# A hybrid decoder layer on eight cores: the row loads and squares of half of the 32 state-only tiles placed in the last sixteen tile steps, the other half one in an attention slot

## The chip, the cores and the metric

The kernel runs on the 8 cores of one Trainium2 chip. Each core has a matrix engine (TensorE, PE in the profile), a vector engine (VectorE, DVE), a scalar engine (ScalarE, ACT), GpSimd (POOL) and SyncE (SP), which here only issues transfers; 16 DMA engines move data between HBM and on-chip memory. Each engine works through its own queue in order, and waits are on semaphores. The metric is the device time of the slowest core in microseconds; lower is better.

## The reference, cut to what matters

One layer: a combined projection of the normalised rows into queries, keys, values and the input `u` of a state space model; attention over a window of 128 with 8 query heads; the state space model; an output projection; a convolutional feed-forward network; a last norm.

```python
def rms_norm(x, g):
    y = xf * lax.rsqrt(jnp.mean(xf * xf, axis=-1, keepdims=True) + NORM_EPS)
    return y * g
...
hn = rms_norm(h, ln1_g[i])
proj = hn @ w_in[i] + b_in[i]      # q, k, v, and u = proj[..., Q_COLS + 2 * KV_COLS:]
attn = sliding_window_gqa(q, k, v, sinks[i])
y = gelu(s5_ssm(u, ...))           # states over the whole sequence
```

x is (2, 8192, 1024) float32. The change touches only the first stages: the sum of squares of each row of x (the mean in `rms_norm`), and the order in which rows are loaded for it.

## The kernel before, in words

Each core makes 2,048 rows of the output. For these it needs attention over its own rows and 128 before them, but the state of the state space model over all rows of its sequence up to its own. So it projects `u` for 64 tiles of 128 rows (`NT = 64`), those of rows before the sequence's start being zero.

**Tiles 0 to 23** (`t < ND`) are normalised on the chip: SyncE loads the rows (`xload(t)`, line 1638, 512 KB into one of three buffers `xt`), ScalarE squares them with a sum (`square(t)`, line 866) and makes the reciprocal root from it with Ln and Exp (`root`, line 877), VectorE multiplies (`norm`, line 1134, into `hnb`), TensorE transposes, ScalarE copies the transposed rows to `hnT` (`turned`, line 885), TensorE projects (`project_u`, line 567).

**Tiles 24 to 63** come already transposed from HBM (`xc`, 256 KB each, issued by GpSimd, `channels`, line 1546). TensorE projects them as they are, and VectorE multiplies by the reciprocal root when it takes `u` out of PSUM (`u_out`, line 1139). Their rows are still loaded and squared, but for that one number for each row alone: the other output of the square goes to `hnb[0]` and is never read. Tiles 32 to 63 feed the state and nothing else; they are the state-only tiles.

The order of work on all engines follows one list, `PLAN`, made by `order()` (line 426), which each engine walks through and takes its own part from. It has 32 **tile steps** and then 18 **attention slots**.

In tile step i, ScalarE squares tile i + 2, makes its root, copies the transposed tile i (up to 23), and then copies the query, key and value products of the step's jobs (`queries`, `value_rows`); the jobs are the query, key and value projections of the tiles 8 to 15 steps back, from step 8 on. VectorE normalises tile i + 1, takes out `u`, does the rotary products (`rope`), and in steps 12 to 20 and 25 to 31 also small operations for the matrices of the state space model (`params`). TensorE transposes tile i, projects `u` of tile i - 1, transposes finished blocks of `u` (`blocks`, `turn_u`) and does the jobs; the rotation's second half (`partners`, line 610) needs ScalarE's copy of the product and follows the next job. In step 24 ScalarE also computes the exponentials and sines (`trig`).

In attention slot a TensorE does the scores of block a, the transposes and value products of block a - 1, `u` of two state-only tiles, one transposed block, and up to slot 12 a transposed piece of the state matrices (`turned weight`) that GpSimd makes (`weight`, three operations a slot). VectorE finds the maxima (`maxima`), masks (`ptb`), takes out `u` twice, copies a block and divides. ScalarE does eight exponentials (`expo`), copies the piece (`LB`), squares and copies the attention rows, and then, at the slot's `tile` entry, squares two state-only tiles and makes their roots in one pair of operations. A slot's scores need the exponentials of the slot before.

SyncE's queue holds the row loads in the order of the tiles. Load t waits until the buffer's last user has let go:

```python
def xload(t):
    s = t % 3
    if t >= 3:
        e.wait_ge(*at("hn" if t - 3 < ND else "sq", t - 3))
    e.dma_start(out=xt[s], in_=xw[8 * WIN[t // 8] + t % 8]).then_inc(*up(f"x_in{s}", t, 16))
```

so that up to tile 23 a buffer is free only when VectorE has normalised its tile, and from 24 on as soon as ScalarE has squared it.

Of the kernel before, what the change touches and what calls it, by code (L numbers as in the profile page):

```python
# [14 lines left out]
AF = mybir.ActivationFunctionType  # L15
ALU = mybir.AluOpType
# [6 lines left out]
G = 32  # L23
# [49 lines left out]
NT = 64  # L73
NJ = 257
NA = 32
ND = 24
WIN = (5, 6, 7, 4, 3, 2, 1, 0)


def build_program(known):  # L80
# [6 lines left out]
    xw = din("xw", [NT, 128, D])  # L87
# [24 lines left out]
    cs1_d = din("cs1", [128, G * 16])  # L112
    cs2_d = din("cs2", [128, G * 16])
# [18 lines left out]
    ps = [psum[:, i, :] for i in range(8)]  # L132
# [4 lines left out]
    def at(name, event):  # L137
        return sem[name], cnt.of(name, event)
# [4 lines left out]
    def up(name, event, by=1):  # L143
        return sem[name], cnt.up(name, event, by)
# [4 lines left out]
    def f32(name, n):  # L149
        t = nc.alloc_sbuf_tensor_at(name, [128, n], F32, offset=base + 4 * top[0])  # L150
        top[0] += (n + 7) // 8 * 8
        return t[:]

    def bf(name, n):
        t = nc.alloc_sbuf_tensor_at(name, [128, n], BF, offset=base + 4 * top[0])
        top[0] += (n // 2 + 7) // 8 * 8
        return t[:]
# [48 lines left out]
    xt = [f32(f"xt{i}", 1024) for i in range(3)]  # L206
    hnb = [bf(f"hnb{i}", 1024) for i in range(3)]
    ub = [bf(f"ub{i}", 8 * 512).rearrange("p (g t c) -> p g t c", g=G, t=8) for i in range(2)]
    sst_ = f32("sst", 16)
    sst = [sst_[:, 2 * i:2 * i + 2] for i in range(8)]  # L210
    R_T = top[0]
    def hx(t):
        return hnT[1 if t < NA else 0].rearrange("p c t b -> p (c t b)")[:, t % 8 * 1024:(t % 8 + 1) * 1024]
# [15 lines left out]
    def block(c, k):  # L229
        top[0] = R_Z + (c * 3 + k) * 1024  # L230
# [9 lines left out]
            pr[nm] = f32("p_" + nm, G)  # L240
    block(0, 1)
    bs1, bs2 = (f32(nm, 512).rearrange("p (g c) -> p g c", g=G) for nm in ["bs1_s", "bs2_s"])
    block(1, 1)
    an9, ki9, rad9 = (f32(nm, G * 9).rearrange("p (g t) -> p g t", g=G) for nm in ["an9", "ki9", "rad9"])
    block(2, 1)
# [32 lines left out]
    cs1, cs2 = (f32(nm, 512).rearrange("p (g c) -> p g c", g=G) for nm in ["cs1_s", "cs2_s"])  # L278
# [144 lines left out]

    def order():
        turned = []
        for i in range(NA):
            s, t = divmod(i, 8)
            yield "tile", i  # L430
            if 0 < i <= ND:
                yield "u", i - 1
            if s > 0 and 1 <= t < 5:
                yield "blocks", 4 * (s - 1) + t - 1
            if s > 0 and t == 5 and WIN[s - 1] == 5:
                yield "edge", 0
            js = jobs(WIN[s - 1]) if s > 0 else []
            a, b = (max(0, 2 * t - 8), max(0, 2 * t - 6)) if s == 1 else (t, t + 1)
            for j in js[len(js) * a // 8:len(js) * b // 8]:
                yield "job", (WIN[s - 1],) + j  # L440
                if turned:
                    yield "partner", turned.pop()
                if j[0] == "r":
                    yield "cosines", (WIN[s - 1],) + j
                    turned.append((WIN[s - 1],) + j)
            if i == 11:
                yield "step", "dt"
            if ND < i:
                yield "u", i - 1
            if 12 <= i < 21:  # L450
                yield "params", 0
            if i == ND:
                yield "step", "trig"
            if i > ND:
                yield "params", 1
                yield "params", 1
        assert not turned
        yield "u", NA - 1
        for a in range(18):
            if a < 17:  # L460
                yield "scores", a
                yield "max", a
            if a > 0:
                yield "turned rows", a - 1
                yield "u", 30 + 2 * a
            if a < 12:
                yield "weight", a
            if 0 < a <= 12:
                yield "turned weight", a - 1
            if a == 12:  # L470
                yield "keep", 0
            if a > 0:
                yield "blocks", 11 + a
            if a == 17:
                yield "blocks", 29
            if a > 0:
                yield "values", a - 1
            if 0 < a < 17:
                yield "u", 31 + 2 * a
            if a > 0:  # L480
                yield "rows", a - 1
            if a < 16:
                yield "tile", 32 + 2 * a
        for k in (30, 31):
            yield "blocks", k
    PLAN = [p for p in order() if p != ("u", NT)]
    assert sorted(n for step, n in PLAN if step == "u") == list(range(NT))
    assert sorted(n for step, n in PLAN if step == "blocks") == list(range(32))

    def u_bank(t):  # L490
        return 6 + t % 2 if t < NA else 6
# [6 lines left out]
    tp_user = []  # L498
    for step, n in PLAN:
        if step == "tile" and n < ND:  # L500
# [359 lines left out]
    def act(e):  # L860
# [3 lines left out]
        e.wait_ge(*at("warm", "table"))  # L864

        def square(t):
            s = t % 3
            e.wait_ge(*at(f"x_in{s}", t))
            if 3 <= t <= ND:
                e.wait_ge(*at("hn_tp", t - 3))  # L870
            if t >= 8:
                e.wait_ge(*at("u_out", t - 8))
            if t > NA + 2:
                e.wait_ge(*at("sq", t - 1))
            e.activation(hnb[s] if t < ND else hnb[0], xt[s], AF.Square, scale=1.0 / 32, accum_out=sst[t % 8][:, 0:1]).then_inc(*up("sq", t))  # L875

        def root(t, n):
            c = 2 * (t % 8)
            ms, rs = sst_[:, c:c + 2 * n - 1:2], sst_[:, c + 1:c + 2 * n:2]
            e.wait_ge(*at("sq", t + n - 1))  # L880
            e.activation(rs, ms, AF.Ln, bias=epst).then_inc(*up("ln", t))
            e.wait_ge(*at("ln", t))
            e.activation(rs, rs, AF.Exp, scale=-0.5).then_inc(*up("rstd", t))
# [40 lines left out]
        for step, n in PLAN:  # L924
# [6 lines left out]
            if step == "tile" and n < NA:  # L931
                square(n + 2)
                root(n + 2, 1)
                if n < ND:
                    turned(n)
            if step == "tile" and NA <= n < NT - 2:
                square(n + 2)
                square(n + 3)
                root(n + 2, 2)
            if step == "blocks" and z_by(n) == "z_act":  # L940
                e.wait_ge(*at("z_tp", n))
                e.activation(z_place(n), psb[4 + tp_at["z_act", n] % 2].rearrange("p (g b) -> p g b", g=8), AF.Copy).then_inc(*up("z_act", n))
# [171 lines left out]
        for n in range(16):  # L1114
            s = n % 2
# [7 lines left out]
    def dve(e):  # L1123
# [10 lines left out]
        def norm(t):  # L1134
            s = t % 3
            e.wait_ge(*at("rstd", t))
            e.tensor_scalar(hnb[s], xt[s], sst[t % 8][:, 1:2], None, ALU.mult).then_inc(*up("hn", t))

        def u_out(t):
            s = t // 8  # L1140
            e.wait_ge(*at("u_acc", t))
            if t == 0:
                e.wait_ge(*end("bub_in"))
            if s >= 2 and t % 8 == 0:
                e.wait_ge(*at("z_tp", 4 * (s - 2) + 3))
            if t >= ND:
                e.wait_ge(*at("rstd", t if t < NA + 2 else t - t % 2))
                if t in (ND, ND + 8, ND + 24):
                    e.wait_ge(*at("bias_q", WIN[s] // 2))
                e.scalar_tensor_tensor(ub[s % 2][:, :, t % 8, :], ps[u_bank(t)].rearrange("p (g c) -> p g c", g=G), sst[t % 8][:, 1:2],  # L1150
                                       bubf[WIN[s] // 2 % 2].rearrange("p (g c) -> p g c", g=G), ALU.mult, ALU.add).then_inc(*up("u_out", t))
                return
            e.scalar_tensor_tensor(ub[s % 2][:, :, t % 8, :], bub.rearrange("p (g c) -> p g c", g=G), flags[:, WIN[s] // 2:WIN[s] // 2 + 1],
                                   ps[u_bank(t)].rearrange("p (g c) -> p g c", g=G), ALU.mult, ALU.add).then_inc(*up("u_out", t))
# [59 lines left out]
        p = pr  # L1214
# [304 lines left out]
        for n in range(16):  # L1519
            s = n % 2  # L1520
# [113 lines left out]
    def sp(e):  # L1634
        for dst, src in CONSTS[0:3]:
            e.dma_start(out=dst, in_=src).then_inc(*up("consts", "all", 16))

        def xload(t):
            s = t % 3
            if t >= 3:  # L1640
                e.wait_ge(*at("hn" if t - 3 < ND else "sq", t - 3))
            e.dma_start(out=xt[s], in_=xw[8 * WIN[t // 8] + t % 8]).then_inc(*up(f"x_in{s}", t, 16))

        def wload(i):
            ch, s = WCH[i]
# [12 lines left out]
        for t in range(3, NT):  # L1658
            if 4 <= t < 10:
                for i in range(2 * t - 4, min(2 * t - 2, 10)):  # L1660
                    wload(i)
            if t == 10:
                for dst, src in SSM_IN:
                    e.dma_start(out=dst, in_=src).then_inc(*up("consts2", "all", 16))
            if t == NT - 1:
                e.wait_ge(*at("lb_tp", 11))
                for dst, src in ((cs1, cs1_d), (cs2, cs2_d)):
                    e.dma_start(out=dst.rearrange("p g c -> p (g c)"), in_=src).then_inc(*up("cl_in", "all", 16))
            xload(t)
        e.wait_ge(*at("cl", 3))  # L1670
        for r in (0, 64):
            e.dma_start(out=LY2[r:r + 64], in_=CL[64 - r:128 - r, :, 16:144]).then_inc(*up("ly2", "all", 16))
# [236 lines left out]
```

## Time and profile before

| what | us |
|---|---|
| median of 3 runs (1099.46 to 1101.01) | 1100.86 |
| the profiled execution: its time | 1099.85 |
| its span on the slowest core (core 3) | 1098.3 |
| spans of the eight cores | 1087.8 to 1098.3 |
| TensorE busy | 868.1 |
| VectorE busy | 757.7 |
| ScalarE busy | 627.3 |
| GpSimd busy | 414.9 |

The profile is one execution, shown for core 3. What lies around the span is 1.55 us (1099.85 less 1098.3). Busy times of engines overlap, so they don't add up to the span. Row loads run up to 306 us; the tile steps end at about 182 us, the attention slots at about 335 us, and what follows (the state space model, the output projection, the feed-forward network) is not touched. "Idle before, <- releaser" names what ended a wait.

### The profile page before, as it was taken

To read this page: it belongs to the slowest core of one execution; us is meant where nothing else is said; L and a number is where in the kernel's file an instruction comes from. 1 tells how busy PE (TensorE), PEld (TensorE's weight loads), DVE (VectorE), ACT (ScalarE), POOL (GpSimd) and SP (SyncE) were. 2 spreads that over 40 slices of the span, in tenths; PEclk is the share of its full clock that TensorE was granted. 3 is DMA by queue.
4 is the path that set the end of the run, shared out by engine and by line. 5 is a ranking of instruction groups with operands and counts; after the bars stand their busy time and mean duration, and the time that the engine had idled before them with its cause. 6 is when DMAs were issued, how large, how long until landed. Compare 5 with 4: busy or idle time off the path is not lost.

```text
span 1098.3 us, 18840 instructions; the slowest of 8 cores (1087.8 to 1098.3 us)
## 1 busy us (share of the span) xinstructions
PE 868.1 (79%) x5383; PEld 462.4 (42%) x5383; DVE 757.7 (69%) x1273; ACT 627.3 (57%) x1258; POOL 414.9 (38%) x364
## 2 busy tenths in 40 slices
PE   2689986877784243443788799999999999999997
PEld 1355442444443122221333355555555555444443
DVE  3457667778778899982688878888888888433232
ACT  3686653889876576735644566666666666311111
POOL 0503425998206255441400045555555555100000
PEclk9999997899997577656899999999999999999999
DMA  8933571979910442277056433333333332233332
GB/s 219 297 120 118 162 166 38 207 184 204 203 47 2 60 78 58 52 199 230 1 175 208 174 115 116 115 116 116 115 116 116 115 117 77 96 115 115 116 114 77
DMA packets 52020, 139.33 MB, mean 127 GB/s; under 512 B 14840, under 2 KB 19576, under 8 KB 48704
## 3 DMA queue, kind: packets, MB, share of 16 engines
q1 hardware_dynamic: 45424, 125.29, 35.7%
q0 software_dynamic: 6496, 12.85, 7.2%
q8 instruction: 46, 0.75, 0.3%
q14 instruction: 54, 0.44, 0.1%
HBM read 125.97 MB, written 20.99 MB: 134 GB/s over the span
## 4 chain that ended last, share of the span: by engine, by line
PE 65%; DVE 11%; issue 7%; DMA 7%; ACT 5%; SPq 4%; DVEq 0%; POOL 0%; ACTq 0%; POOLq 0%
PE psum L831 28%; PE psum L857 14%; PE psum L575 7%; PE psum L792 3%; PE psum L607 3%; DMA xt<-xw 3%; PE psum L802 3%; DMA gs<-Zp 2%; DVE ptb L1325 2%; PE psum L583 1%; DVE xr L1481 1%; SPq L1676 1%; SPq L1657 1%; ACT hnb L875 1%; PE psum L764 1%
## 5 line engine op out<-in xcount | busy, mean ns | idle before, releaser
L831 PE MATMUL psum<-hn2T,wub 128*128 128x412 bf16 (+1 forms) x1760 | 308.3, 338 | 1.3 <-ACT hn2T L1083 1.3
L831 PEld LDWEIGHTS psum<-hn2T,wub 128*128 128x128 bf16 x1760 | 172.1, 98 | 136.8 <-issue 3.3
L1510 DVE SCALAR_TENSOR_TENSOR accv<-psum,cw_s,accv 128x410 f32<-128x410 f32 (+1 forms) x220 | 140.9, 640 | 52.8 <-ACT accv L1101 52.8
L1627 POOL TENSOR_TENSOR actT<-accg,accv 128x410 bf16<-128x410 f32 (+1 forms) x110 | 116.3, 1058 | 122.9 <-ACT accg L1106 122.9
L857 PE MATMUL psum<-wdb,actT 128*128 128x512 bf16 x704 | 152.1, 379 | 0.0
L575 PE MATMUL psum<-winu,hnT 128*128 128x512 bf16 x512 | 131.0, 403 | 16.6 <-ACT hnT L893 14.8
L1510 DVE SCALAR_TENSOR_TENSOR accg<-psum,cw_s,accg 128x410 f32<-128x410 f32 (+1 forms) x220 | 139.9, 636 | 4.2 <-ACT accg L1101 4.1
L1101 ACT ACTIVATE accv<-psum,cb_s,cw_s 128x410 f32<-128x410 f32 (+1 forms) x110 | 76.5, 696 | 75.2 <-PE psum L831 74.2
L857 PEld LDWEIGHTS psum<-wdb,actT 128*128 128x128 bf16 x704 | 68.9, 98 | 83.0
L1101 ACT ACTIVATE accg<-psum,cb_s,cw_s 128x410 f32<-128x410 f32 (+1 forms) x110 | 76.5, 696 | 30.2 <-PE psum L831 28.3
L1119 ACT ACTIVATE osq<-ob 128x1024 bf16<-128x1024 f32 x16 | 16.9, 1058 | 125.7 <-DVE ob L1527 125.7
L875 ACT ACTIVATE hnb<-xt 128x1024 bf16<-128x1024 f32 x64 | 67.5, 1054 | 29.5 <-DMA xt<-xw 28.1
L1609 POOL CAST wub<-wus 128x2048 bf16<-128x2048 f32 x22 | 41.6, 1892 | 102.0 <-DMA wus<-wup 101.5
L575 PEld LDWEIGHTS psum<-winu,hnT 128*128 128x128 bf16 x512 | 49.2, 102 | 71.9 <-issue 29.3
L1527 DVE TENSOR_TENSOR ob<-psum,hr 128x512 f32<-128x512 f32 x32 | 22.1, 692 | 76.4 <-PE psum L857 74.0
L1596 POOL TENSOR_SCALAR diag<-ident_b,dsk_s 128x128 bf16<-128x128 bf16 x32 | 36.8, 1150 | 73.8 <-PE psum L727 73.5
L919 ACT ACTIVATE pbf<-psum,negm 128x129 bf16<-128x129 f32 x136 | 48.2, 386 | 21.1 <-DVE negm L1198 21.1
L1106 ACT ACTIVATE accg<-accg 128x410 f32<-128x410 f32 (+1 forms) x110 | 59.0, 536 | 1.0 <-DVE accg L1510 1.0
L607 PE MATMUL psum<-hnT,winq 128*128 128x512 bf16 (+2 forms) x240 | 49.3, 351 | 2.3 <-DVE tA L1177 2.2
L792 PE MATMUL psum<-woutb,qT 128*128 128x512 bf16 (+1 forms) x136 | 36.4, 393 | 14.6 <-DVE xr L1481 14.6
L1563 POOL TENSOR_TENSOR qT<-tA,tB 128x512 bf16<-128x512 f32 (+1 forms) x20 | 22.1, 1105 | 58.7 <-DVE tB L1175 58.7
L723 PE MATMUL psum<-P,CL 128*128 128x257 bf16 x32 | 10.5, 327 | 42.0 <-DVE P L1433 37.7
(242 smaller groups left out, 1496.2 us busy)
## 6 DMA issues: line engine op xcount, KB each, us to landing
xt<-xw SPq DMA_DIRECT2D x64, 512.0 KB, 5.1
wus<-wup SPq DMA_DIRECT2D x22, 1024.0 KB, 6.2
wds<-wdown SPq DMA_DIRECT2D x22, 512.0 KB, 4.0
hnT<-xc POOLq DMA_DIRECT2D x40, 256.0 KB, 7.1
xr<-xo SPq DMA_DIRECT2D x16, 512.0 KB, 4.0
hs<-xr SPq DMA_DIRECT2D x16, 512.0 KB, 2.7
hr<-hs SPq DMA_DIRECT2D x16, 512.0 KB, 4.1
out<-ob SPq DMA_DIRECT2D x16, 512.0 KB, 2.9
```

The lines of the kernel that those rows point to most:

```text
L575: ins = e.matmul(ps[u_bank(t)], h[:, dc, t % 8, :] if t < ND else hx(t)[:, dc * 128:(dc + 1) * 128], winu[:, dc, :], start=(dc == 0), stop ...
L607: ins = e.matmul(o[:, 0:num], winq[:, dc, n * 128:(n + 1) * 128], cols(hn, dc), start=(dc == 0), stop=(dc == 7))
L792: ins = e.matmul(ps[4 + 2 * hf][0:r, :], qTt[:, f, t0 + 120:t0 + 120 + r], woutb[:, f, hf * 512:(hf + 1) * 512], start=(f == 0), stop=(f = ...
L831: ins = e.matmul(ps[(2 * k + gv) % 8][:, 0:n + 2], wgt[:, dc, gv * 128:(gv + 1) * 128], hn2T[:, dc, t0:t0 + n + 2], start=(dc == 0), stop= ...
L857: ins = e.matmul(ps[b], actT[:, f, n * 128:(n + 1) * 128], wdb[:, f, hf * 512:(hf + 1) * 512], start=(f == 0), stop=(f == NFC - 1))
L875: e.activation(hnb[s] if t < ND else hnb[0], xt[s], AF.Square, scale=1.0 / 32, accum_out=sst[t % 8][:, 0:1]).then_inc(*up("sq", t))
L919: e.activation(pbf[n % 2][:, h, 0:129], ps[h // 2][:, h % 2 * 256:h % 2 * 256 + 129], AF.Exp, bias=negm[:, h:h + 1], accum_out=rsum[n % 2] ...
L1101: e.activation(acc[k % 3][:, 0:n], ps[(2 * k + gv) % 8][:, 2:n + 2], AF.Identity, bias=cb[:, ch:ch + 1], scale=cw3[:, ch, 2:3]).then_inc(* ...
L1106: e.activation(a, a, AF.Silu).then_inc(*up("silu", k))
L1510: e.scalar_tensor_tensor(a, ps[(2 * k + gv) % 8][:, 1 - i:n + 1 - i], cw3[:, ch, 1 - i:2 - i], a, ALU.mult, ALU.add).then_inc(*up("tap", ( ...
L1609: e.tensor_copy(wub[fc % 2] if fc else wub0, wus if fc else wus0).then_inc(*up("wu", fc))
L1627: e.tensor_tensor(actT[:, fc, t0:t0 + n], accg[k % 3][:, 0:n], accv[k % 3][:, 0:n], ALU.mult).then_inc(*up("act_out", k))
```

## The change

The 30 squares of tiles 34 to 63 leave the `tile` entries of the attention slots, where they stood two in a slot (slots 0 to 14), and become entries `extra` of the plan. Sixteen of them (tiles 34 to 49) stand one at the end of each of the tile steps 16 to 31; fourteen (50 to 63) stand one in each of the slots 0 to 13. The row loads follow the same order (`XSEQ`), still through three buffers, so that in the steps 16 to 31 two tiles are loaded in a step. The roots of tiles 34 to 49 are made by one pair of operations on 16 columns at slot 0, those of the others in pairs in every second slot. The unread output of the squares 24 to 49 goes to a scrap tile `junk`. The load of `cs1` and `cs2` moves behind the last row load.

```diff
+    late = f32("late", 2 * NT - 2 * NA).rearrange("p (t k) -> p t k", k=2)
+
+    def stat(t):
+        return sst[t % 8] if t < NA + 2 else late[:, t - NA, :]
...
+    block(3, 1)
+    junk = bf("sq_junk", 1024)
...
+    def extra(i):
+
+        return (NA + 2 + i - 16,) if i >= 16 else ()
...
+            for t in extra(i):
+                yield "extra", t
...
             if a < 16:
                 yield "tile", 32 + 2 * a
+            if a < 14:
+                yield "extra", NA + 18 + a
...
+    XSEQ = [0, 1] + [n + 2 * (step == "tile") for step, n in PLAN if step == "tile" and n < NA or step == "extra"]
+    assert sorted(XSEQ) == list(range(NT))
+    X_AT = {t: i for i, t in enumerate(XSEQ)}
+    to_junk = [t for t in XSEQ if t >= ND]
+    JUNK_BEFORE = dict(zip(to_junk[1:], to_junk))
...
         def square(t):
-            s = t % 3
-            e.wait_ge(*at(f"x_in{s}", t))
-            if 3 <= t <= ND:
+            e.wait_ge(*at(f"x_in{X_AT[t] % 3}", t))
+            if 3 <= t < ND:
                 e.wait_ge(*at("hn_tp", t - 3))
-            if t >= 8:
+            if 8 <= t < NA + 2:
                 e.wait_ge(*at("u_out", t - 8))
-            if t > NA + 2:
-                e.wait_ge(*at("sq", t - 1))
-            e.activation(hnb[s] if t < ND else hnb[0], xt[s], AF.Square, scale=1.0 / 32, accum_out=sst[t % 8][:, 0:1]).then_inc(*up("sq", t))
+            if t in JUNK_BEFORE:
+                e.wait_ge(*at("sq", JUNK_BEFORE[t]))
+            e.activation(hnb[t % 3] if t < ND else junk if t < NA + 18 else hnb[0], xt[X_AT[t] % 3], AF.Square, scale=1.0 / 32, accum_out=stat(t)[:, 0:1]).then_inc(*up("sq", t))
...
-            if step == "tile" and NA <= n < NT - 2:
-                square(n + 2)
-                square(n + 3)
-                root(n + 2, 2)
+            if step == "extra":
+                square(n)
+                if n > NA + 18 and n % 2:
+                    root(n - 1, 2)
+            if step == "scores" and n == 0:
+                root(NA + 2, 16)
...
-                e.wait_ge(*at("rstd", t if t < NA + 2 else t - t % 2))
+                e.wait_ge(*at("rstd", t - t % 2 if t >= NA + 18 else min(t, NA + 2)))
...
-        def xload(t):
-            s = t % 3
-            if t >= 3:
-                e.wait_ge(*at("hn" if t - 3 < ND else "sq", t - 3))
-            e.dma_start(out=xt[s], in_=xw[8 * WIN[t // 8] + t % 8]).then_inc(*up(f"x_in{s}", t, 16))
+        def xload(i):
+            t = XSEQ[i]
+            if i >= 3:
+                e.wait_ge(*at("hn" if XSEQ[i - 3] < ND else "sq", XSEQ[i - 3]))
+            e.dma_start(out=xt[i % 3], in_=xw[8 * WIN[t // 8] + t % 8]).then_inc(*up(f"x_in{i % 3}", t, 16))
...
-            if t == NT - 1:
-                e.wait_ge(*at("lb_tp", 11))
-                for dst, src in ((cs1, cs1_d), (cs2, cs2_d)):
-                    e.dma_start(out=dst.rearrange("p g c -> p (g c)"), in_=src).then_inc(*up("cl_in", "all", 16))
             xload(t)
+        e.wait_ge(*at("lb_tp", 11))
+        for dst, src in ((cs1, cs1_d), (cs2, cs2_d)):
+            e.dma_start(out=dst.rearrange("p g c -> p (g c)"), in_=src).then_inc(*up("cl_in", "all", 16))
```

## Rows read from the trace of the kernel before

**Rows 1.** Cores: span, and mean granted clock as a share of full.
```profile
core 3: 1098.3 us, clock 0.915
core 4: 1096.3 us, clock 0.910
```

**Rows 2.** Windows by stage, core 3: length, busy us (instructions) of each engine, clock, DMA.
```profile
96.00:118.00 22.00, 21.98 (x144) 11.56 (x143) 18.83 (x30) 15.57 (x30) 7.85 (x8) 1.00 0.35 109
158.00:182.00 24.00, 18.63 (x93) 8.21 (x91) 20.77 (x35) 8.07 (x17) 6.32 (x5) 0.97 0.23 75
205.00:275.00 70.00, 54.01 (x556) 33.09 (x557) 56.81 (x84) 63.67 (x218) 65.23 (x45) 0.98 0.86 199
```

**Rows 3.** Timeline of tile steps 17 to 19: start, duration, engine, line [idle before <- releaser].
```profile
94.55 0.69 ACT L904 ACTIVATE qs<-psum,ball_s 128x512 bf16<-128x512 f32 x1 [1.25 <-PE psum L607]
...
97.89 0.75 DVE L1137 TENSOR_SCALAR hnb<-xt,sst 128x1024 bf16<-128x1024 f32 x1 [0.37 <-DVE p_th L1224]
98.71 5.40 SPq L1642 DMA_DIRECT2D xt<-xw  x2
...
99.12 0.69 ACT L904 ACTIVATE qs<-psum,ball_s 128x512 bf16<-128x512 f32 x1 [1.19 <-PE psum L607]
...
99.70 1.05 ACT L875 ACTIVATE hnb<-xt 128x1024 bf16<-128x1024 f32 x1
...
103.68 0.69 ACT L904 ACTIVATE qs<-psum,ball_s 128x512 bf16<-128x512 f32 x1 [0.26 <-PE psum L607]
...
105.36 0.38 PE L618 MATMUL psum<-qs,partner_s 128*128 128x512 bf16 x1
```

**Rows 4.** The row loads issued from 96 to 120 us: time to landing.
```profile
DMA to landing us min/median/max: 3.8/4.0/4.1
```

**Rows 5.** Timeline of tile steps 21, 22, 24 and 25.
```profile
115.16 0.75 DVE L1137 TENSOR_SCALAR hnb<-xt,sst 128x1024 bf16<-128x1024 f32 x1 [0.18 <-DVE an L1253]
...
116.03 0.69 ACT L904 ACTIVATE qs<-psum,ball_s 128x512 bf16<-128x512 f32 x1 [0.46 <-PE psum L607]
...
116.61 1.05 ACT L875 ACTIVATE hnb<-xt 128x1024 bf16<-128x1024 f32 x1
...
120.32 0.69 ACT L904 ACTIVATE qs<-psum,ball_s 128x512 bf16<-128x512 f32 x1 [0.92 <-PE psum L607]
...
122.00 0.38 PE L618 MATMUL psum<-qs,partner_s 128*128 128x512 bf16 x1
...
135.70 1.04 ACT L875 ACTIVATE hnb<-xt 128x1024 bf16<-128x1024 f32 x1
...
140.44 0.59 PE L618 MATMUL psum<-qs,partner_s 128*128 128x512 bf16 x1 [4.33 <-ACT qs L904]
```

**Rows 6.** Windows of three slots (7, 15 and 16), from scores to scores.
```profile
244.74:252.94 8.20, 6.48 (x70) 3.92 (x69) 6.76 (x11) 7.74 (x28) 7.77 (x6) 1.00 0.87 194
...
313.71:321.60 7.89, 6.02 (x61) 3.50 (x61) 6.45 (x10) 6.69 (x24) 0.00 (x0) 0.99 0.00 0
321.60:329.34 7.74, 5.95 (x63) 3.59 (x61) 6.64 (x10) 4.08 (x20) 0.00 (x0) 1.00 0.00 0
```

**Rows 7.** The chain of work through slot 8: start, us, what.
```profile
256.62 1.29 DVE ptb L1325 x2
...
258.04 0.61 PE psum L583 x8
...
259.12 1.73 PE psum L575 x8
...
261.23 0.59 PE psum L636 x8
```

**Rows 8.** Timeline of slots 11 and 12: a late row load, and what it holds.
```profile
290.08 1.06 ACT L875 ACTIVATE hnb<-xt 128x1024 bf16<-128x1024 f32 x1 [2.51 <-DMA xt<-xw]
...
295.84 0.38 PE L660 MATMUL psum<-ident_b,attb 128*128 128x128 bf16 x4 [2.17 <-ACT LB L958]
```

**Rows 9.** The window right behind that wait, columns as in Rows 2.
```profile
297.00:301.00 4.00, 4.00 (x23) 2.12 (x22) 3.34 (x5) 3.18 (x9) 0.00 (x0) 0.59 0.80 207
```

More of the change, by code:

```diff
@@ L866, in square @@
         def square(t):
-            s = t % 3
-            e.wait_ge(*at(f"x_in{s}", t))
-            if 3 <= t <= ND:
+            e.wait_ge(*at(f"x_in{X_AT[t] % 3}", t))
+            if 3 <= t < ND:
                 e.wait_ge(*at("hn_tp", t - 3))
-            if t >= 8:
+            if 8 <= t < NA + 2:
                 e.wait_ge(*at("u_out", t - 8))
-            if t > NA + 2:
-                e.wait_ge(*at("sq", t - 1))
-            e.activation(hnb[s] if t < ND else hnb[0], xt[s], AF.Square, scale=1.0 / 32, accum_out=sst[t % 8][:, 0:1]).then_inc(*up("sq", t))
+            if t in JUNK_BEFORE:
+                e.wait_ge(*at("sq", JUNK_BEFORE[t]))
+            e.activation(hnb[t % 3] if t < ND else junk if t < NA + 18 else hnb[0], xt[X_AT[t] % 3], AF.Square, scale=1.0 / 32, accum_out=stat(t)[:, 0:1]).then_inc(*up("sq", t))
         def root(t, n):
-            c = 2 * (t % 8)
-            ms, rs = sst_[:, c:c + 2 * n - 1:2], sst_[:, c + 1:c + 2 * n:2]
+            ms, rs = (stat(t)[:, k:k + 1] if n == 1 else late[:, t - NA:t - NA + n, k] for k in range(2))
             e.wait_ge(*at("sq", t + n - 1))
@@ L1136, in norm @@
             e.wait_ge(*at("rstd", t))
-            e.tensor_scalar(hnb[s], xt[s], sst[t % 8][:, 1:2], None, ALU.mult).then_inc(*up("hn", t))
+            e.tensor_scalar(hnb[s], xt[X_AT[t] % 3], sst[t % 8][:, 1:2], None, ALU.mult).then_inc(*up("hn", t))
         def u_out(t):
@@ L1146, in u_out @@
             if t >= ND:
-                e.wait_ge(*at("rstd", t if t < NA + 2 else t - t % 2))
+                e.wait_ge(*at("rstd", t - t % 2 if t >= NA + 18 else min(t, NA + 2)))
                 if t in (ND, ND + 8, ND + 24):
                     e.wait_ge(*at("bias_q", WIN[s] // 2))
-                e.scalar_tensor_tensor(ub[s % 2][:, :, t % 8, :], ps[u_bank(t)].rearrange("p (g c) -> p g c", g=G), sst[t % 8][:, 1:2],
+                e.scalar_tensor_tensor(ub[s % 2][:, :, t % 8, :], ps[u_bank(t)].rearrange("p (g c) -> p g c", g=G), stat(t)[:, 1:2],
                                        bubf[WIN[s] // 2 % 2].rearrange("p (g c) -> p g c", g=G), ALU.mult, ALU.add).then_inc(*up("u_out", t))
```

## The prediction, made before the changed kernel was run

> **What bounds the kernel now.** I read the spans of the cores first, since the metric is the slowest. Core 3 is 2.0 us behind core 4, the next [rows 1]. Then the busy times by stage [rows 2]: each stage the change touches has another limit. From 96 to 118 us (tile steps 17 to 21) TensorE is busy 21.98 of 22 us, and ScalarE 15.57. From 158 to 182 us VectorE is (20.77 of 24), and ScalarE has time in plenty. In the slots (205 to 275 us) four engines are close together: POOL 65.23, ScalarE 63.67, VectorE 56.81 of 70, and the DMA engines have a share of 0.86. Busy shares can't say which of the four ends last, so I followed the timeline and the chain of waits.
>
> In a slot, the chain [rows 7] is: VectorE masks (ptb, 256.62), TensorE transposes a block (258.04), does the values and then eight matmuls of u (259.12), the attention rows and the scores (261.23), VectorE finds the maxima, and masks again 8.2 us after 256.62. ScalarE isn't in it. The reader is to see that no square and no load stands in that chain. Rows of slots say it again [rows 6]: slot 7 takes 8.20 us; slot 15, without the state matrices' piece but with the last two squares beside it, 7.89; slot 16, where ScalarE is busy 4.08 us instead of 6.69, 7.74. Taking two squares out of the way of a slot was worth 0.15 us.
>
> One place in the slots differs: on core 3 a row load is 2.51 us late at 290.08, and TensorE waits 2.17 us for ScalarE at 295.84 [rows 8]. Each slot has the loads of two tiles of rows (512 KB each) and two of `xc` (256 KB each) to carry. Core 4 has no such wait.
>
> **What the change moves.** A square costs ScalarE 1.05 us plus its accumulator read: 1.24 us until its next operation. Thirty leave the slots; fourteen come back, sixteen go to the steps 16 to 31. Fifteen pairs of root operations become eight. The load issues on SyncE are as many as before; only their order and their waits change, and nothing but row loads, and at the end cs1 and cs2 (which only the stage behind the slots reads), is queued behind them.
>
> *In the slots.* ScalarE is relieved of 1.24 us in a slot and more in slot 14, and 0.5 MB of the 1.5 MB of a slot go. By the chain this gives 0 in slots 0 to 13 and 0.15 in slot 14 [rows 6]; I take 0.2. The late load of slot 11 I take as gone, since a buffer then has one load a slot to wait for and not two. That would free core 3 of 2.2 us, but core 4, which has no such wait, then is the slowest, 2.0 us ahead: the metric gets **2.0**. The bounds of all that the slots give: 0, if the load stays late, and 0.43 us (8.20 less POOL's 7.77 [rows 6]) in each of 12 slots, 5.2 in all beside the 2.0, if ScalarE did set the pace.
>
> *In the tile steps.* There are two costs. The first is the square itself at the end of a step, 1.24 us, in front of the next step's square, root, copy and query copies, for which TensorE waits. While TensorE is the bound, ScalarE waits for it: 1.25 us in step 17, 1.19 in step 18 [rows 3], 0.92 in step 22 [rows 5]. These waits take up most of the square; in step 21 the wait before the query copy is only 0.46 [rows 5], and the rest, 0.8 us, comes through. In step 24 the extra square stands between the sines and the square at 135.70, at a place where TensorE waits 4.33 us for ScalarE's query copy [rows 5]: all 1.24 us come through. From then on ScalarE has time (8.07 of 24 us busy from 158 on [rows 2]), and I count 0.
>
> The second cost is the wait for the rows, and it is the larger. Three buffers now serve two tiles a step. By XSEQ the load of extra tile 36, squared at the end of step 18, waits until tile 19 is normalised (three places before it). Before, that wait held a load that was needed two to three steps later; now it holds one that is needed in the same step. Tile 19 is normalised at 97.89 + 0.75 = 98.64, the load issued at 98.71 [rows 3], landed 4.0 later [rows 4], at 102.7. ScalarE is through with step 18 at 99.12 + 0.69, about 99.7. So it stands 3.0 us, then squares for 1.24, and begins step 19 at 104.0 instead of 99.70: 4.3 late. Its query copy of that step had waited 0.26 us, so it comes 4.0 late, at 107.7, and ends at 108.4. TensorE needs it at 105.36 [rows 3] and gets on at 108.5: **3.1** us lost.
>
> The loads of extras 37 and 38 come in time, because ScalarE is behind them. That of extra 39 waits for tile 22: normalised at 115.16 + 0.75 = 115.9 [rows 5], with 3.1 of delay 119.0, landed at 123.0. ScalarE ends step 21 at 116.03 + 0.69 = 116.7, plus 3.1 + 0.8 = 120.6. It stands 2.4 us, squares for 1.24 and begins step 22 at 124.3 (123.0 + 1.24) instead of 116.61: 7.7 late. The query copy of 120.32 had 0.92 of wait: 6.8 late. TensorE's product at 122.00 had about 0.9 in hand after that copy's end at 121.0, so it is **5.9** late. Extras 40 and 41 again find their rows there. With the 1.24 of step 24 the tile steps end **7.1** us late, and after them VectorE is the bound [rows 2], whose work hangs on these products and is shifted as a whole.
>
> Bounds of this term: 2.0 us below (0.8 + 1.24, if no load is late), and above 7.1 + 4.0, one more whole load latency, if the loads of steps 25 to 28, which meet the burst of `xc`, come late too.
>
> *TensorE's clock.* A wait can cost once more: behind the 2.17 us of wait at 295.84 [rows 8] the granted clock was 0.59 over four microseconds [rows 9], close to the lower level of 1.2 GHz. That is 4 x 0.41 = 1.6 us of TensorE's work, where it is the bound. I expect two waits, of 3.1 and some 2.4 us, and count one such loss, **1.6**; none would be 0, two 3.3. The Trainium skill (TensorE: Matmul & The Clock Gate, HAM oscillation) says that waits for DMA between matmuls let the clock fall again and again, and that keeping the work contiguous is worth more than the waits alone; by that rule both waits would be charged, and the sum would be 1.7 us higher.
>
> **The sum**: 7.1 + 1.6 - 2.0 - 0.2 = +6.5. Against the profiled execution's own time, 1098.3 of span and 1.55 around it, 1099.85 + 6.5 = 1106.4. The median of the runs is 1.0 above that execution, so I forecast **1107.4** us, 0.6% slower.
>
> **Rivals.**
>
> *A. The slots were ScalarE's after all (faster).* For it: ScalarE is busy 7.74 of 8.20 us in slot 7 and TensorE only 6.48 [rows 6], and the exponentials start as soon as both the maxima and ScalarE's own roots are done. Against it: the chain, and slot 16. Slots 1 to 12 would go to POOL's 7.77, giving 5.2 + 2.0 = 7.2 us. It decides once the tile steps cost less than 5.0; with their lower bound of 2.0 the time would be 1100.86 - 7.2 - 0.2 + 2.0 = 1095.5. The Trainium skill (Perfetto Trace Analysis, Identifying the Most-Contended Engine) has the rule behind it: relieve the engine with the highest occupancy first. By that rule this change must gain in the slots; the rows of slots 15 and 16 speak against it. Chance 0.15.
>
> *B. The loads come in time (no change).* If tile 19 and 22 were normalised 3 us earlier with respect to ScalarE, or if the order gave the loads their place earlier, only 2.0 is left, against 2.2 gained: 1100.7. For it: the loads of 38, 40 and 41 do come in time by the same reckoning. Against it: the two norms stand where they stand [rows 3, 5], behind VectorE's small operations. Chance 0.12.
>
> *C. More waits (slower still).* Both clock losses and one more late load: 7.1 + 4.0 + 3.3 - 2.2 = +12.2, 1113. For it: DMA is full when `xc` starts. Against it: from tile 24 on a buffer is free as soon as it is squared. Chance 0.13.
>
> **How the numbers follow.** Forecast 0.60, A 0.15, B 0.12, C 0.13. The forecast's own range is 1102.5 (half of the waits, no clock loss) to 1110. The range that holds 8 in 10 takes in B and part of A and C: 1096.5 to 1112. A change of under 0.2% (2.2 us) can't be told from none by a measurement of this kernel. A gives faster in 0.13, and the low tail of B and of the forecast 0.07: faster 0.20. B's middle and 0.02 more: same 0.09. The rest, 0.71, is slower.
>
> **What the profile of the changed kernel would show.** ScalarE waiting for row loads some 3 us ahead of the square at the end of step 18, and some 2.4 us at the end of step 21; TensorE's product of the rotation waiting for ScalarE's copy in steps 19 and 22, and slower matmuls behind one of the two; the start of the slots some 7 to 9 us later than before; slots of 8.2 us as before with ScalarE idle for over 1 us in each; no late row load in the slots. The prediction is wrong if slots of 7.8 us appear, or if the square of tile 36 finds its rows there.

## The result, and the profile after

The changed kernel takes 1117.31 us (median of four runs, 1114.1 to 1117.95), the kernel before 1100.93 us beside it: a ratio of 1.0133, 95% interval 1.0108 to 1.0159, 14.6 us slower. That is slower, as forecast, but 9.9 us above the forecast and 5.3 above the range. A ratio is to executions of the kernel before that ran beside the changed one; from here on a difference in us is the excess of a ratio over 1, times 1100.9. In some executions the cores of one die have a lower granted clock and the time is longer (one of the kernel before: 1203.5 us, with clocks of 0.80 to 0.81 on four cores); ratios leave these out.

The profiled execution is one of 1114.1 us. Its cores, as in [rows 1]:

```profile
core 3: 1107.9 us, clock 0.917
...
core 5: 1096.0 us, clock 0.911
core 6: 1112.6 us, clock 0.900
core 7: 1108.3 us, clock 0.911
```

Core 6 is now the slowest, and it has the lowest clock; the cores lie 16.6 us apart (before 10.5, from 1087.8 to 1098.3). Over the eight cores the mean span rose from 1093.7 to 1105.8.

The stage of the tile steps in windows, core 6, columns as in [rows 2] (those are core 3's):

```profile
96.00:118.00 22.00, 18.36 (x103) 9.33 (x102) 13.31 (x19) 13.28 (x24) 5.27 (x6) 0.84 0.47 168
118.00:140.00 22.00, 16.89 (x84) 7.86 (x83) 9.88 (x15) 13.58 (x27) 4.80 (x4) 0.84 0.58 168
140.00:158.00 18.00, 11.68 (x58) 5.19 (x57) 7.31 (x11) 13.48 (x30) 8.11 (x11) 0.81 0.93 198
158.00:182.00 24.00, 21.34 (x110) 9.84 (x109) 17.46 (x38) 16.93 (x34) 6.72 (x7) 1.00 0.84 233
```

In the first window TensorE did 103 matmuls where it had done 144 [rows 2], in 18.36 busy us and not 21.98: it stands, and part of what it does is done at a clock of 0.50. Where that is, the timeline shows. Steps 18 and 19, the row loads on SyncE's queue, ScalarE and TensorE; after the arrow, what was waited for (L893 is the square, L921 the query copy, L637 the product with the partner):

```profile
96.89 0.81 SPq L1661 DMA_DIRECT2D xt<-xw  x2
...
97.31 0.69 ACT L921 ACTIVATE qs<-psum,ball_s 128x512 bf16<-128x512 f32 x1
100.74 1.06 ACT L893 ACTIVATE sq_junk<-xt 128x1024 bf16<-128x1024 f32 x1 [2.74 <-DMA xt<-xw]
...
103.09 1.06 ACT L893 ACTIVATE hnb<-xt 128x1024 bf16<-128x1024 f32 x1 [1.20 <-DMA xt<-xw]
...
106.69 0.68 ACT L921 ACTIVATE qs<-psum,ball_s 128x512 bf16<-128x512 f32 x1
...
107.52 0.58 PE L637 MATMUL psum<-qs,partner_s 128*128 128x512 bf16 x1 [3.63 <-ACT qs L921]
```

The wait of 2.74 us is the one foretold for extra tile 36 (3.0). Right behind it stands a second one, not foretold: tile 21, of the stage itself, comes 1.20 us late. Its load stood behind that of tile 36 in SyncE's queue, so it was issued only with it (the row with x2), and the two transfers lie on the DMA engines together. The product then takes 0.58 us where it took 0.38 [rows 3]: the clock has fallen. The windows around it:

```profile
104.00:107.00 3.00, 0.00 (x0) 0.00 (x0) 0.00 (x0) 2.82 (x7) 0.56 (x1) 0.84 0.80 318
107.00:110.00 3.00, 2.48 (x12) 1.50 (x13) 2.35 (x4) 3.00 (x6) 0.95 (x1) 0.50 0.00 0
110.00:113.00 3.00, 3.00 (x15) 1.57 (x14) 1.38 (x2) 1.48 (x4) 1.51 (x3) 0.52 0.36 91
113.00:116.00 3.00, 3.00 (x18) 1.35 (x15) 0.91 (x2) 0.69 (x1) 0.00 (x0) 1.00 1.02 408
```

TensorE starts nothing in three microseconds and then runs at half its clock, the 1.2 GHz level, for over six: some 3.4 us of full-speed work lost. At the end of step 21 and in steps 25 to 28 of the same core it goes on:

```profile
125.17 1.06 ACT L893 ACTIVATE sq_junk<-xt 128x1024 bf16<-128x1024 f32 x1 [3.52 <-DMA xt<-xw]
128.01 1.06 ACT L893 ACTIVATE sq_junk<-xt 128x1024 bf16<-128x1024 f32 x1 [1.69 <-DMA xt<-xw]
...
131.52 0.58 PE L637 MATMUL psum<-qs,partner_s 128*128 128x512 bf16 x1 [4.60 <-ACT qs L921]
...
157.82 1.06 ACT L893 ACTIVATE sq_junk<-xt 128x1024 bf16<-128x1024 f32 x1 [2.63 <-DMA xt<-xw]
...
162.41 1.06 ACT L893 ACTIVATE sq_junk<-xt 128x1024 bf16<-128x1024 f32 x1 [1.85 <-DMA xt<-xw]
164.95 1.06 ACT L893 ACTIVATE sq_junk<-xt 128x1024 bf16<-128x1024 f32 x1 [1.40 <-DMA xt<-xw]
```

The last three are late because their loads take longer: they lie under the burst of `xc`, five loads of `xc` that GpSimd issues from 143.7 to 145.8 us. Issue to landing of the row loads issued from 96 to 112 us, and then of those from 144 to 160:

```profile
DMA to landing us min/median/max: 3.7/4.2/5.6
...
DMA to landing us min/median/max: 7.2/8.7/9.5
```

The trace of before had this already, outside the window of [rows 4]: on core 6 the one row load issued from 140 to 143 us, under the same burst (there at 130.4 to 132.5 us), took 7.4 us.

```profile
DMA to landing us min/median/max: 7.4/7.4/7.4
```

The slots are as long as before. Two scores on core 6, 8.19 us apart, and what ScalarE's exponentials waited for in the slots from 205 us on, of after on core 6 (to 330 us) and then of before on core 3 (to 320 us; total, times, longest):

```profile
253.00 0.62 PE L655 MATMUL psum<-kT,qT 64*128 64x256 bf16 x8
261.19 0.65 PE L655 MATMUL psum<-kT,qT 64*128 64x256 bf16 x8
```
```profile
ACT pbf L936 <- DVE negm L1217: 28.4, 14, 4.5
```
```profile
ACT pbf L919 <- DVE negm L1198: 3.7, 12, 1.3
```

ScalarE got its free time and stands in it: 28.4 us of waiting for the maxima instead of 3.7 (26.9 if after is read to 320 us too), in slots of the same 8.2 us [rows 6].

### The profile page after: what moved, and what is told of

Read it like the earlier page. It is cut to its first block, busy times and chain, and to the rows that moved or that the text cites. A ratio compares the mean times of both kernels' runs of the same rounds, so it can differ in the third digit from the quotient of the medians.

```text
span 1112.6 us, 18791 instructions; the slowest of 8 cores (1096.0 to 1112.6 us)
## 1 busy us (share of the span) xinstructions
PE 880.2 (79%) x5383; PEld 466.4 (42%) x5383; DVE 759.4 (68%) x1273; ACT 620.7 (56%) x1244; POOL 415.4 (37%) x364
## 4 chain that ended last, share of the span: by engine, by line
PE 65%; DVE 11%; DMA 9%; issue 7%; ACT 5%; SPq 2%; DVEq 0%; POOL 0%; ACTq 0%; POOLq 0%
PE psum L850 27%; PE psum L876 14%; PE psum L594 8%; DMA xt<-xw 5%; PE psum L811 3%; PE psum L821 3%; DMA gs<-Zp 2%; DVE ptb L1344 2%; PE psum L626 2%; PE psum L602 1%; DVE xr L1500 1%; SPq L1694 1%; DMA wstD<-wout 1%; PE psum L655 1%; PE psum L783 1%
## 5 line engine op out<-in xcount | busy, mean ns | idle before, releaser
L594 PE MATMUL psum<-winu,hnT 128*128 128x512 bf16 x512 | 133.6, 408 | 13.4 <-ACT hnT L910 11.7
L893 ACT ACTIVATE hnb<-xt 128x1024 bf16<-128x1024 f32 x38 | 40.0, 1053 | 26.7 <-DMA xt<-xw 26.5
```

The costliest lines, as they stand in the source:

```text
L594: ins = e.matmul(ps[u_bank(t)], h[:, dc, t % 8, :] if t < ND else hx(t)[:, dc * 128:(dc + 1) * 128], winu[:, dc, :], start=(dc == 0), stop ...
L893: e.activation(hnb[t % 3] if t < ND else junk if t < NA + 18 else hnb[0], xt[X_AT[t] % 3], AF.Square, scale=1.0 / 32, accum_out=stat(t)[:, ...
```

## Experiments

**Which part costs.** Three kernels take the parts of the change one by one. The fourth of this set gives the extra tiles their own row buffer.

Own buffer: tiles 34 to 49 go to a fourth row buffer; the stage's own tiles keep their ring of three (`X_BUF` is 3 for the former, and `X_OLD` names the tile that had the buffer before).

```
+    OWN = range(NA + 2, NA + 18)
+    RING = [t for t in XSEQ if t not in OWN]
+    X_BUF = {t: i % 3 for i, t in enumerate(RING)}
...
-            t = XSEQ[i]
-            if i >= 3:
-                e.wait_ge(*at("hn" if XSEQ[i - 3] < ND else "sq", XSEQ[i - 3]))
+            t = L_SEQ[i]
+            if t in X_OLD:
+                e.wait_ge(*at("hn" if X_OLD[t] < ND else "sq", X_OLD[t]))
```

> All squares and all loads as in the changed kernel, but the sixteen extra tiles of the tile steps have a fourth buffer of their own, so the loads of the tile steps' tiles wait for the same releases as before the change. If the waits for rows in a ring that the norms hold are the cost (waits theory), the stops of ScalarE at the ends of steps 18 and 21 and both clock losses behind them go, and what is left is 2.0 us of squares less some 2 us of the slots: 1099 to 1104 us. If the squares on ScalarE are the cost (squares rival), or the traffic itself, it stays at 1112 us or above.

Measured: 1108.29 us, ratio 1.0078 (1.0056 to 1.0100), +8.6. Above the expected 1099 to 1104: the ring is part of the loss and not all of it. The stops at the ends of steps 18 and 21 shrank to 1.17 and 1.07 us, but on its page's core (core 5) ScalarE now waited 18.9 us for rows in twelve waits, seven of them, 14.9 us in all, from 147 us on:

```profile
ACT sq_junk L909 <- DMA xt<-xw: 18.9, 12, 4.0
```

Squares only: tiles 34 to 49 are not loaded; their squares run at their places on data that lies ready (so their scale is not computed).

```
+    XSEQ = [t for t in XSEQ if not NA + 2 <= t < NA + 18]
...
-... xt[X_AT[t] % 3], AF.Square, ...
+... xt[X_AT[t] % 3] if t in X_AT else still, AF.Square, ...
```

> The changed kernel without the loads of tiles 34 to 49; their sixteen squares are done, at their places, on resident data of the same shape. Left out: the row sums of these tiles, so u of them is wrong. Waits theory: 2.0 us of squares, less what the slots give: 1099 to 1103 us. Squares rival: 1112 us or above.

Measured: ratio 0.9999 (0.9985 to 1.0012). The squares cost nothing that can be measured.

Loads only: all rows are loaded in the changed order, but the square of tiles 34 to 49 takes 16 of 1024 columns.

```
+            if NA + 2 <= t < NA + 18:
+                e.activation(junk[:, 0:16], xt[X_AT[t] % 3][:, 0:16], AF.Square, ...)
+                return
```

> The changed kernel with the loads of tiles 34 to 49 in the same ring, but only 16 of 1024 columns squared (some 0.3 us in place of 1.05), so ScalarE still waits for the rows and frees the buffer. Left out: the sums of these tiles. Waits theory: the stops for rows stay (they even grow by the squares' time that no longer passes beforehand), clock losses too: 1109 to 1116 us. Squares rival: back to about 1101 us.

Measured: 1111.54 and 1111.77 us in two runs, ratio 1.0107 (1.0077 to 1.0138), +11.8. The cost comes with the loads.

Neither: no load, and a square of 16 columns for these sixteen tiles; slots as in the changed kernel.

> Neither the loads nor the full squares of tiles 34 to 49; the slots as in the changed kernel, one load and one square each. Left out: the sums of these tiles. It shows what the slots alone give. If the slots' chain runs through TensorE and VectorE (forecast): 8.2 us a slot as before, and 1098 to 1100 us in all. If ScalarE or the DMA engines set the slots (rival A of the prediction): slots of 7.8 us and about 1094 us.

Measured: 1099.21 us, ratio 0.9993 (0.9977 to 1.0009). So the relief of the slots is worth 0.8 us, with an interval from a gain of 2.5 to a loss of 1.0.

**Which steps cost.** Eight extra tiles instead of sixteen stay in the tile stage. The other eight are squared in slots 0 to 7, two a slot.

```
-        return (NA + 2 + i - 16,) if i >= 16 else ()
+        return (NA + 2 + i - 16,) if 16 <= i < 24 else ()
...
-            if a < 14:
-                yield "extra", NA + 18 + a
+            for t in ((NA + 10 + 2 * a, NA + 11 + 2 * a) if a < 8 else (NA + 18 + a,) if a < 14 else ()):
+                yield "extra", t
```

> Only the eight extra tiles of steps 16 to 23 stay in the tile stage; the other eight go into the slots, two per slot in slots 0 to 7. Theory (most of the loss arises in steps 18 to 24: a load that waits in the ring of three for a norm, two tiles of the stage whose own loads then come late, and the clock that falls in those gaps): the delay of the query copies read in the changed kernel's traces is 10 to 13 us by step 24, so 1110 to 1114 us. Rival (the loss is the xc burst of steps 25 to 28, whose loads take 7 to 9 us to land): 1101 to 1104 us.

Measured: 1110.18 us, ratio 1.0097 (1.0069 to 1.0126), +10.7. The second kernel has `24 <= i < 32` there:

> Only eight extra tiles, in steps 24 to 31, stay in the tile stage; the others go into the slots as in the kernel of steps 16 to 23. Theory (most of the loss arises in steps 18 to 24, little is left for the burst): 1101 to 1105 us. Rival (loads under the burst of xc carry half of the loss or more): 1107 us or more. That the slots gain by the second half being gone from slots 8 to 15 would show as under 1100; not expected.

Measured: ratio 1.0011 (0.9994 to 1.0028), +1.2. The eight tiles of steps 16 to 23 alone bring three quarters of the loss, as the theory had it. The two halves together bring 11.9 of the 14.6 us; the rest comes only with all sixteen.

**Whether the slots had anything to give.** The kernel before without the 30 row loads and squares of its slots (their scale is not computed; the pairs of root operations stay):

```
-                square(n + 2)
-                square(n + 3)
+                e.wait_ge(*at("u_out", n - 5))
...
-        for t in range(3, NT):
+        for t in range(3, NA + 2):
```

> The kernel before without the loads and squares of the 30 state-only tiles that its slots hold (the square roots stay, so 30 tiles' scale is not computed). The most that any placing of these rows outside the slots could gain. Theory (the slots are bound by TensorE, and the loads are covered but for the one late load of slot 11): 1098 to 1100.5 us. Rival (the slots are bound by ScalarE's work, of which each square is 1.2 us): 16 slots 0.4 us shorter, 1094 us or less.

Measured: 1099.42 us, ratio 0.9990 (0.9974 to 1.0006). With all thirty squares and loads gone ScalarE waits still longer in the slots, on the core of its page:

```profile
ACT pbf L920 <- DVE negm L1198: 38.3, 14, 3.1
```

**Ring, transfer or clock.** The kernel of steps 16 to 23 once more, its eight tiles in a fourth buffer (`OWN = range(NA + 2, NA + 10)`):

> The kernel of steps 16 to 23 (1110.18 us, 1.0097 of the kernel before), its eight extra tiles loaded into a fourth row buffer of their own, so that no load of theirs waits for a norm and no load of the stage waits for an extra square. Theory (the ring's wait is most of the cost in these steps): 1101 to 1104 us. Rival (the transfers themselves, sharing the DMA engines with the stage's own row loads, are the cost): 1107 us or more.

Measured: 1104.14 us, ratio 1.0027 (1.0007 to 1.0046), +3.0. So the order of the ring with its waits was 7.7 of the 10.7 us.

The same kernel in its ring of three, with nearly no bytes for these tiles:

```
+            cols = slice(0, 64 if NA + 2 <= t < NA + 10 else 1024)
-            e.dma_start(out=xt[i % 3], in_=xw[8 * WIN[t // 8] + t % 8])
+            e.dma_start(out=xt[i % 3][:, cols], in_=xw[8 * WIN[t // 8] + t % 8][:, cols])
```

> The kernel of steps 16 to 23 with its ring of three, but of each of its eight extra tiles only 64 of 1024 columns are loaded (the rest of the buffer is squared as it lies). Waits in the order of the loads stay; nearly no bytes are moved. Theory (the issue of the load waits for the norm, and what follows it in the queue with it; the transfer's own 4 us come on top): about half of the cost goes, 1104 to 1107 us. Rival 1 (all is the transfer): 1101 us or less. Rival 2 (all is the order of waits): 1108 us or more.

Measured: 1107.21 us, ratio 1.0066 (1.0042 to 1.0090), +7.3, just above the expected 1104 to 1107. Without the bytes two thirds of the loss stay. What remains is that a load can't be issued before the norm, and that the loads behind it in the queue can't either: ahead of tile 21, whose load stands behind that of tile 36, ScalarE waits 1.5 to 2.0 us on each of the eight cores. Core 2:

```profile
103.73 1.06 ACT L893 ACTIVATE hnb<-xt 128x1024 bf16<-128x1024 f32 x1 [2.00 <-DMA xt<-xw]
```

TensorE kept busy during the two waits:

```
+            if (w, h, cj) in ((6, 0, 4), (6, 1, 3)):
+                for _ in range(12):
+                    e.matmul(o, winq[:, 0, 0:128], winu[:, 0, :], start=True, stop=True)
             e.wait_ge(*at("q_out", i))
```

> The changed kernel with twelve 128x512 matmuls of no use ahead of the partner product of steps 19 and 22, the two places at which TensorE stands and its granted clock falls to 0.50. Theory (each fall costs about 2.2 us beside the wait itself, and the matmuls lie inside the wait): 3 to 5 us less than the changed kernel, 1111 to 1114 us. Rival 1 (the fall costs nothing, since TensorE is not what the chain waits for just then): the same as the changed kernel, 1116 to 1119. Rival 2 (the matmuls outlast the wait): slower than it, up to 1122.

Measured: 1112.46 us, ratio 1.0117 (1.0072 to 1.0162). To hold against it, the changed kernel again:

> The changed kernel once more, unchanged, on the same chip as the two others: 1114 to 1118 us, 1.012 to 1.015 of the kernel before. It is what the kernel with the twelve added matmuls (1.0117) is to be held against.

Measured: 1116.51 us, ratio 1.0141 (1.0087 to 1.0195). That is 2.6 us less with the added matmuls, but the intervals overlap. Two of the four executions of the second set (1119.61 and 1119.0 us) also have a core with a mean clock of 0.88, which no other one of the changed kernel has. In the profiled one it is core 2, the slowest: in the slots its clock is 0.76 where core 4's is 0.98, and it loses another 13 us there. So the times don't show a gain. Cores 2 and 4 from 205 to 275 us:

```profile
205.00:275.00 70.00, 57.77 (x484) 33.58 (x485) 51.78 (x72) 45.19 (x162) 59.89 (x41) 0.76 0.61 127
...
205.00:275.00 70.00, 54.47 (x565) 33.10 (x562) 56.80 (x83) 51.99 (x188) 65.78 (x46) 0.98 0.64 130
```

The tile steps of the traces say more, since every core of every execution is a case of its own. In this one of the changed kernel, core 4 has nearly the same stop in step 19 as core 6 above, and keeps its clock. Its first square and product, and the windows behind them:

```profile
98.57 1.06 ACT L893 ACTIVATE sq_junk<-xt 128x1024 bf16<-128x1024 f32 x1 [2.84 <-DMA xt<-xw]
...
105.12 0.38 PE L637 MATMUL psum<-qs,partner_s 128*128 128x512 bf16 x1 [3.43 <-ACT qs L921]
```
```profile
104.00:107.00 3.00, 1.88 (x15) 1.10 (x16) 1.75 (x4) 3.00 (x6) 0.43 (x1) 1.00 0.35 145
107.00:110.00 3.00, 3.00 (x22) 1.59 (x21) 2.65 (x3) 2.09 (x5) 2.05 (x3) 1.00 0.28 46
```

How late the query copy of step 23 is can be read on each core: the time from the stage's first query copy to it, against the same in the trace of before. The two copies of core 6, before and after, are 54.98 and 68.87 us apart, so it is 13.9 late:

```profile
69.58 0.47 ACT L921 ACTIVATE qs<-psum,ball_s 128x256 bf16<-128x256 f32 x1
...
138.45 0.69 ACT L921 ACTIVATE qs<-psum,ball_s 128x512 bf16<-128x512 f32 x1 [2.57 <-PE psum L626]
```
```profile
70.17 0.47 ACT L904 ACTIVATE qs<-psum,ball_s 128x256 bf16<-128x256 f32 x1
...
125.15 0.69 ACT L904 ACTIVATE qs<-psum,ball_s 128x512 bf16<-128x512 f32 x1 [0.75 <-PE psum L607]
```

Read in this way on the sixteen cores of both executions of the changed kernel, with the falls of the clock between 98 and 138 us counted in two-microsecond windows:

```
falls   late at step 23, us                                  mean
none    6.6, 8.2, 7.3, 6.9                                    7.3
one     8.1, 8.1, 7.5                                         7.9
two     12.8, 12.9, 13.3, 12.3, 9.5, 13.9, 11.5, 10.7, 9.3   11.8
```

A fall that lasts 3.4 us is 1.7 us of TensorE's full-speed work, one that lasts twice that 3.4. What it costs the queries is less, and can be read by itself: from the query copy of step 19 to the next one the lateness shrinks by 0.5 us on each of the seven cores without a fall there, and grows by 0.8 to 2.3 on the nine with one. So such a fall costs 1.2 to 1.7 us when it is short and 2.4 to 2.7 when it is long. Rival 1, that the fall costs nothing, is refuted by this. The rest of the difference in the table is not the clock's: cores with two falls also stood longer.

The two executions have 30 stops of TensorE of 1.5 us or more in steps 19 to 22, and 21 falls. All thirteen stops of over 3.5 us had a fall behind them. Of the seventeen shorter ones eight had, the shortest of 1.96 us, and the longest without was that of 3.43 us above. With the added matmuls the longest stop is 3.2 us and only two falls are left on eight cores, both behind stops ahead of the place of these matmuls. But their own time eats what they save: the six cores without a fall were 7.5 to 10.2 late (mean 9.0), 1.7 more than without the added matmuls, and over all cores the mean is 9.8, against 9.9 over the sixteen of the changed kernel. They keep the clock up and gain nothing that shows.

**Why sixteen tiles in their own buffer still cost 8.6 us.** The kernel of steps 24 to 31, its eight tiles in a fourth buffer of one tile:

> The kernel of steps 24 to 31 (1.0011 of the kernel before in the ring of three), its eight extra tiles loaded into a fourth buffer of their own, one after the other. Theory (a single buffer can be loaded again only when the square that reads it is done, and under the burst of xc a load takes 7 to 9 us, so that each extra square waits; in the kernel with sixteen tiles in their own buffer this added 5 to 8 us from step 24 on): 1105 to 1110 us, 1.004 to 1.008. Rival (the sixteen's loss in those steps came from what stood before them): as in the ring, 1100 to 1103 us.

Measured: 1105.45 us, ratio 1.0059 (1.0037 to 1.0080), +6.5, against +1.2 in the ring. Core 4 of both, ScalarE's waits for rows from 138 to 185 us, first with the buffer of its own, then in the ring:

```profile
ACT sq_junk L909 <- DMA xt<-xw: 13.1, 7, 3.7
```
```profile
ACT sq_junk L893 <- DMA xt<-xw: 6.5, 6, 3.3
```

In these steps the ring is released by squares and runs ahead over loads of both kinds. The single buffer can be filled again only when its square is done, so each extra load is one full landing away from its square. The separate buffer helps where the ring waits for norms, and hurts where loads are long; its 3.0 and 6.5 us together are 9.5, near the 8.6 of sixteen tiles in it.

**Where each kernel loses it.** The lateness read as above, mean of the eight cores, at the copy of step 23 and at the last query copy of the tile steps, beside the loss in time:

```
kernel                          step 23   last copy   time
changed                          11.2       13.2     +14.6
changed, second set               8.7       11.8     +15.5
with the added matmuls            9.8       11.8     +12.9
squares only                      0.4        1.7      -0.1
loads only                        8.3       10.1     +11.8
steps 16 to 23                    9.6       10.5     +10.7
  small loads                     7.6        8.6      +7.3
  own buffer                      2.3        3.3      +3.0
steps 24 to 31                    0.0        1.9      +1.2
  own buffer                      0.0        5.5      +6.5
all sixteen, own buffer           2.1        9.6      +8.6
```

The loss in time follows the lateness at the end of the tile steps to within 2 us in all but the second set, whose core 2 was slow in the slots. With their own buffer sixteen tiles cost 2.1 us by step 23 and 7.5 behind it.

## Why the prediction missed

The direction and the cause of the first waits were right: extra tiles 36 and 39 find no rows, because their buffer waits for the norms of tiles 19 and 22. The sum was 6.5 and the loss 14.6. No term was wrong in sign; four were too favourable by over 1 us. Two steps failed most, by about 3 us each on the slowest core. One is the wait in steps 18 to 22, 5.9 us, which counted the late extra tiles and not the stage's own tiles held behind them in the queue. The other is "count one such loss, 1.6", the clock. Each term against what it measured:

- *Wait in steps 18 to 22, forecast 5.9 by step 22.* On cores without a fall of the clock the copies are 7.3 us late by step 23, 1.4 more. On core 6, which sets the metric, some 9.3 of the 13.9 us are left without its two falls, 3.4 more. The waits foretold were there (2.74 and 3.52 us for 3.0 and 2.4). What was missing is the load queued behind: that of the stage's own tile, issued only with the extra one (1.20 and 1.69 us on core 6).
- *Clock, forecast one loss of 1.6.* A short fall costs 1.2 to 1.7 us, so its size was right; but nine of the sixteen cores have two, and some last twice as long. Core 6 has two long ones. Its lateness grows by 2.0 us behind the first, where it shrinks by 0.5 without a fall. It grows by 1.7 behind the second, where cores without a fall lie between -0.9 and +0.1. That makes some 4.6 us for both, 3.0 more than counted. The Trainium skill (TensorE: Matmul & The Clock Gate, HAM oscillation) says that waits for DMA between matmuls throttle the clock again and again. Core 6 agrees, with both stops charged; four of the sixteen core traces show neither.
- *Square in step 24, forecast 1.24.* The delay grows by 1.2 to 1.3 us between the copies of steps 23 and 25 on every core. In the kernel with squares alone it comes through as well, and its time is unchanged: together with the slots' small gain it vanishes in the interval.
- *Steps 25 to 28, forecast 0, with 4.0 as an upper bound only.* On the sixteen cores the delay grows behind the copies of step 25 by -1.0 to +5.3 us, 1.5 on average (0.3 with the squares alone). Loads there take 8.7 us on core 6 and not 4.0. The forecast took the landing time from a quiet window [rows 4]; the trace of before had 7.4 us in this one.
- *Slots, forecast -2.2.* -0.8 by the kernel with neither loads nor squares (a gain of 2.5 at most), -1.1 by the one without any rows in the slots (2.9 at most). The late load of [rows 8] was there on cores 3, 7 and 6 of that execution (2.51, 1.98 and 1.36 us) and is gone on every core now, as foretold. But the metric is the slowest of eight: with the cores that had none some 2 us behind, its removal gives little on average; that is argued, not isolated.

With the measured sizes, the eight cores of this execution are 13.2 us late on average at the last query copy, and less the 0.8 of the slots that is 12.4. The other 2.2 of the 14.6 I put down to the slowest core being picked among eight whose falls differ in number and length; that part is argued and not isolated. It agrees with the span of the cores, 16.6 us from first to last and 10.5 before. Rival C had this very combination, at 1113 and a chance of 0.13; it was too low by the same things.

Rival A, that the slots are ScalarE's, is refuted: 30 squares and 30 loads out of them are worth 0.10%, and 0.26% at the end of the interval, where A had 7.2 us, 0.65%. The Trainium skill (Perfetto Trace Analysis, Identifying the Most-Contended Engine) would relieve the engine with the highest occupancy first. ScalarE, busy 7.74 of 8.20 us [rows 6], was not quite that: GpSimd was, with 7.77, so the rule did not speak for this change as the prediction has it. Relieved, ScalarE only waited longer (28.4 us, then 38.3); GpSimd was not tried. Rival B, that loads come in time, fell with the wait of 2.74 us.

No placement tried beats the kernel before, and the one with no rows in the slots at all bounds what any could bring by some 0.1% (0.26% at the end of its interval).

## What to carry to other kernels

When tiles are added to a ring of buffers, follow each load's release: a load that had two or three steps of slack becomes one that is needed in the same step, and everything behind it in the queue is issued with it. Take the landing time from the window where the load will lie, not from a quiet one. And where a metric is the slowest of eight cores, charge every stop of TensorE of some microseconds with a fall of its clock: here six of eight cores had two falls in one execution and three in the other.

## What was not expected of the hardware

- Nearly the same stop gives a fall on one core and none on another: 3.63 us of wait with a clock of 0.50 after it, 3.43 us with 1.00. All thirteen stops of over 3.5 us had a fall, and eight of the seventeen from 1.5 to 3.5 us. What decides for the shorter ones stays open.
- A fall costs less than TensorE's lost work: 1.7 us of work lost put the query copies back by 1.2 to 1.7 us, 3.4 us of it by 2.4 to 2.7.
- Twelve matmuls of no use ahead of a wait left two falls in sixteen places, and the mean lateness as it was (9.8 against 9.9 us).
- A row load of 512 KB that lands in 4.2 us took 8.7 under the burst of `xc`, and on core 4 of the kernels of steps 24 to 31 7.2 us in the ring and 6.0 with the buffer of its own.
